# Mixer of a transformer layer: more PSUM banks for two stages, half of the projections moved ahead of the turns, and three waits narrowed

**Profiler page.** The page is one execution under the profiler, slowest core; times in us unless marked ns, Lnnn a source line. Parts: engine busy times, 40 slices in busy tenths (PEclk is TensorE's granted clock), DMA queues, the critical chain, the costliest instruction groups (busy, mean ns, idle before and its releaser), DMA issues.

```text
span 3075.6 us, 37846 instructions
## 1 busy us (share of the span) xinstructions
PE 2924.8 (95%) x13559; PEld 2335.8 (76%) x13559; DVE 1518.2 (49%) x2649; ACT 1214.9 (40%) x1851; POOL 1157.9 (38%) x598
## 2 busy tenths in 40 slices
PE   9999999888999999999999988899999998997997
PEld 7888887657788888888888765778888877775665
DVE  4441455455654413444145545574441689457665
ACT  4332233656343322433222365534332252535553
POOL 4444352421354443544444342145444342112221
PEclk9999999999999999999999999999999999999998
DMA  4333232102423332233323210232333222116995
GB/s 154 94 100 103 86 120 83 52 18 62 130 82 95 96 110 82 83 99 102 104 76 120 83 52 18 79 120 87 92 104 103 76 69 62 35 62 222 345 353 201
DMA packets 118573, 324.13 MB, mean 105 GB/s; under 512 B 12464, under 2 KB 48688, under 8 KB 117936
## 3 DMA queue, kind: packets, MB, share of 16 engines
q1 hardware_dynamic: 109024, 305.17, 30.7%
q10 hardware_dynamic: 2800, 8.91, 0.8%
q0 software_dynamic: 6624, 8.41, 0.8%
HBM read 313.52 MB, written 24.64 MB: 110 GB/s over the span
## 4 chain that ended last, share of the span: by engine, by line
PE 79%; DVE 11%; ACT 4%; DMA 3%; issue 3%; POOL 1%; DVEq 0%; SPq 0%; ACTq 0%; another core or an unknown queue 0%; POOLq 0%
PE ps L429 19%; PE ps L432 19%; PE ps L430 19%; PE ps L464 4%; PE ps L1031 2%; DMA mraw<-in_w 2%; PE ps L2096 2%; PE ps L929 1%; DVE cacc L2399 1%; PE ps L572 1%; PE ps L2082 1%; PE ps L2084 1%; PE ps L2083 1%; PE ps L1855 1%; PE ps L491 1%
## 5 line engine op out<-in xcount | busy, mean ns | idle before, releaser
L2835 POOL TENSOR_TENSOR wlo<-raw,whi 128x1024 fp32r<-128x1024 f32 (+1 forms) x368 | 952.2, 2588 | 1456.7 <-ACT whi L627 1456.6
L627 ACT ACTIVATE whi<-raw 128x1024 fp32r<-128x1024 f32 (+1 forms) x368 | 409.4, 1112 | 727.6 <-PE ps L432 656.2
L429 PE MATMUL ps<-xlo,whi 128*128 128x512 f32 x1704 | 667.2, 392 | 6.7 <-DVE sg L1408 4.5
L430 PE MATMUL ps<-xhi,wlo 128*128 128x512 f32 x1704 | 664.8, 390 | 0.0
L432 PE MATMUL ps<-xhi,whi 128*128 128x512 f32 x1704 | 420.8, 389 | 0.0
L429 PEld LDWEIGHTS ps<-xlo,whi 128*128 128x128 f32 x1704 | 321.0, 188 | 75.9 <-POOL wlo L2835 7.0
L430 PEld LDWEIGHTS ps<-xhi,wlo 128*128 128x128 f32 x1704 | 321.0, 188 | 66.2
L432 PEld LDWEIGHTS ps<-xhi,whi 128*128 128x128 f32 x1704 | 319.9, 188 | 66.4
L429 PE MATMUL ps<-hlo,whi 128*128 128x512 f32 x704 | 277.3, 394 | 0.0
L430 PE MATMUL ps<-hhi,wlo 128*128 128x512 f32 x704 | 275.5, 391 | 0.0
L759 DVE SCALAR_TENSOR_TENSOR xa<-ps,xa 128x512 f32<-128x512 f32 x48 | 33.1, 689 | 367.2 <-PE ps L432 367.2
(11 more groups left out here) (617 smaller groups left out, 4854.2 us busy)
## 6 DMA issues: line engine op xcount, KB each, us to landing
raw<-in_gu SPq DMA_DIRECT2D x176, 512.0 KB, 3.5
raw<-in_mix SPq DMA_DIRECT2D x96, 512.0 KB, 3.6
mraw<-in_w SPq DMA_DIRECT2D x23, 2048.0 KB, 13.0
raw<-in_dn SPq DMA_DIRECT2D x64, 704.0 KB, 4.0
mdraw<-in_w SPq DMA_DIRECT2D x23, 1024.0 KB, 13.9
raw<-in_w SPq DMA_DIRECT2D x32, 512.0 KB, 3.5
gate_rows<-tails SPq DMA_DIRECT2D x32, 256.0 KB, 4.3
sgmn<-gate_rows SPq DMA_DIRECT2D x16, 512.0 KB, 4.2
```

What stands on the lines that cost most here:

```text
L429: nc.tensor.matmul(out, whi[:, slot, cols], rlo, start=first and t == 0, stop=False)
L430: nc.tensor.matmul(out, wlo[:, slot, cols], rhi, start=False, stop=False)
L627: nc.scalar.activation(whi[:, s, 0:n], raw[:, r, 0:n], ACT.Copy).then_inc(hi_done, 1)
L2835: nc.gpsimd.tensor_tensor(wlo[:, s, 0:n], raw[:, r, 0:n], whi[:, s, 0:n].bitcast(F32), ALU.subtract).then_inc(w_ready, 1)
```

**Starting point.**

- median of 3 runs: 3088.51 us (3078.47 to 3090.74)
- profiled execution: 3077.43 us, its span 3075.6 us
- TensorE busy: 2924.8 us, 95%
- VectorE busy: 1518.2 us, 49%
- ScalarE, GpSimd busy: 1214.9 us, 1157.9 us
- DMA, mean over the span: 105 GB/s
- chain that ended last: PE 79%, DVE 11%, ACT 4%, DMA 3%

**Reference program.**

```python
def token_mixer(x, ...):
    c_q, c_kv, k_pe, q_n, kv_n, g_n, gate_m, gate_n = jnp.split(x @ w_in, offsets, axis=-1)
    q = (rms_norm(c_q, q_norm_g) @ w_uq).reshape(B, T, MLA_HEADS, MLA_NOPE + MLA_ROPE)
    kv = (rms_norm(c_kv, kv_norm_g) @ w_ukv).reshape(B, T, MLA_HEADS, MLA_NOPE + MLA_V)
    ...
    o_m = mla_attention(q_nope, q_pe, k_nope, k_pe, v_m).reshape(B, T, MLA_HEADS * MLA_V)
    ...
    o_n = nsa_attention(qn, k_c, kvs[:, :, 1], k_s, kvs[:, :, 3], k_w, kvs[:, :, 5], gates, ...)
    y = jax.nn.sigmoid(gate_m) * (o_m @ w_proj_mla) + jax.nn.sigmoid(gate_n) * (o_n @ w_proj_nsa)
    return y @ w_out

def first_block(x, ...):
    for l in range(DEPTH):          # 2
        x = layer_norm(ALPHA * x + 0.5 * swiglu(x, ...), ln_f1_g[l], ln_f1_b[l])
        x = layer_norm(ALPHA * x + token_mixer(x, ...), ln_mix_g[l], ln_mix_b[l])
        x = layer_norm(ALPHA * x + 0.5 * swiglu(x, ...), ln_f2_g[l], ln_f2_b[l])
    return x
```

**Modification.** Input tiles take the banks 0, 1, 3, 4 in turn; latent tiles take six banks in turn. Tile j of the input waits for tile j-4 to be emptied, latent tile n for tile n-6. The compressed scores of query tile qt wait for qt-2, not qt-1. The wait for the finished compressed output moves from ahead of the sparse attention to its first value product. The sparse halves of projections 0 and 1 go ahead of and behind the transposes, and the banks of the projections are 0, 1 (sparse half) and 6, 7 (latent half); the first latent half waits for each split tile by itself. The first two output tiles run as a pair: seven of eight slices of each, then the last slice of each. The idle products at the sync point write another bank.

```diff
                 if kt == 0:
                     pe.wait_ge(S["pthi_ready"], 4 * G + 4)
+                    if G == 0:
+                        pe.wait_ge(S["qs_used"], QT)
...
+    MLA_BANK = (0, 1, 4, 5, 2, 3)
...
             elif j >= 2:
-                pe_x_block(pe, L, G_MIX, 0, j, j % 2, j + 1)
+                pe_x_block(pe, L, G_MIX, 0, j, UP_BANK[j % 4], j - 1 if j >= 4 else None)
...
         pe.wait_ge(S["sig_ready"], 1)
+        pe.wait_ge(S["tile_free"], 2 + 12)
...
         def scores(qt):
-            if qt:
-                pe.wait_ge(S["cmp_scored"], qt)
+            if qt >= 2:
+                pe.wait_ge(S["cmp_scored"], qt - 1)
...
-        pe.wait_ge(S["qs_used"], QT)
         pe.wait_ge(S["qklo_ready"], 6)
         pe_nsa(pe, L)
...
-            out = ps[t % 2][:]
+            out = ps[MLA_BANK[n % 6]][:]
...
-            elif n % 2 == 0:
-                pe.wait_ge(S["tile_free"], T_UQ + 2 + n // 2)
-            else:
-                pe.wait_ge(S["tile_moved"], n // 2)
+            elif n >= 6 and n % 2 == 0:
+                pe.wait_ge(S["tile_free"], T_UQ + 2 + n // 2 - 2)
+            elif n >= 6:
+                pe.wait_ge(S["tile_moved"], n // 2 - 2)
...
         pe_units_whole(pe, mla_units, nsa_bank, p_mla, s_ring, head, feed)
+        def half(m, s_, ready=None):
+            return products(proj_bank(m, s_), [((G_PROJ + m) % 4, kk, othi[:, kk, :], otlo[:, kk, :])
+                                               for kk in range(4 * s_, 4 * s_ + 4)], ready=ready)
+
+        pe.wait_ge(S["mix_used"], 2)
+        pe.wait_ge(S["v_ready"], 4)
+        pe.wait_ge(gate_raw, L * N_GATES + (N_GATES - 1))
+        pe.wait_ge(w_ready, L * G_LAYER + (G_PROJ + 1 + 2))
+        half(0, 1)
         pe.wait_ge(S["o_used"], 8)
         pe.wait_ge(S["o_whole"], 1)
         for t in range(4):
             for qt in range(QT):
                 ins = nc.tensor.transpose(ps[2 + t][:, qt * P:(qt + 1) * P], o_mla[:, qt, t * P:(t + 1) * P], ident)
             ins.then_inc(S["aux_ready"], 1)
-        with pe.Fori(0, 2) as i:
-            for m in range(4):
-                pe.wait_ge(S["mix_used"], i * 4 + (m + 1))
-                b0 = 4 * ((m + 1) % 2)
-                pe.wait_ge(w_ready, L * G_LAYER + i * 4 + (G_PROJ + m + 1 + 2))
-                for s_ in (1, 0):
-                    pe.wait_ge(S["v_ready"], 8 - 4 * s_)
-                    ins = products(ps[b0 + 2 + s_][:], [((G_PROJ + m) % 4, kk, othi[:, kk, :],
-                                                         otlo[:, kk, :]) for kk in range(4 * s_, 4 * s_ + 4)])
-                ins.then_inc(w_free, 1)
-        for j in range(KT):
-            pe_x_block(pe, L, G_OUT, 0, j, j % 2, T_OUT + j + 1, x=(yhi, ylo),
-                       ready=(lambda k: pe.wait_ge(S["mix_used"], k + 3)) if j == 0 else None)
+        pe.wait_ge(gate_raw, L * N_GATES + N_GATES)
+        pe.wait_ge(w_ready, L * G_LAYER + (G_PROJ + 2 + 2))
+        half(1, 1)
+        for m in range(KT):
+            pe.wait_ge(S["mix_used"], m + 1)
+            if m >= 2:
+                pe.wait_ge(w_ready, L * G_LAYER + (G_PROJ + m + 1 + 2))
+                half(m, 1)
+            half(m, 0, (lambda t: pe.wait_ge(S["v_ready"], 5 + t)) if m == 0 else None).then_inc(w_free, 1)
+        pe_out_pair(pe, L)
+        for j in range(2, KT):
+            pe_x_block(pe, L, G_OUT, 0, j, j % 2, T_OUT + j + 1, x=(yhi, ylo))
             if j == 4:
                 pe_shift(pe)
+
+    def pe_out_pair(pe, L):
+
+        def add(j, k):
+            w_hi, w_lo = (w[:, (G_OUT + j) % 4, k * P:k * P + P] for w in (whi, wlo))
+            nc.tensor.matmul(ps[j][:], w_hi, ylo[:, k, :], start=k == 0, stop=False)
+            nc.tensor.matmul(ps[j][:], w_lo, yhi[:, k, :], start=False, stop=False)
+            return nc.tensor.matmul(ps[j][:], w_hi, yhi[:, k, :], start=False, stop=k == KT - 1)
+        for j in range(2):
+            pe.wait_ge(w_ready, L * G_LAYER + (G_OUT + j + 1 + 2))
+            pe.wait_ge(S["tile_free"], T_OUT + j + 1)
+            if j == 0:
+                pe.wait_ge(S["mix_used"], 2 + KT - 1)
+            else:
+                pe.wait_ge(S["y_own"], 4 * (KT - 1) + 2)
+            for k in range(KT - 1):
+                add(j, k)
+        pe.wait_ge(S["mix_used"], 2 + KT)
+        for j in range(2):
+            add(j, KT - 1).then_inc(w_free, 1)
+
+    def proj_bank(m, s_):
+
+        return ps[(m % 2) if s_ else 6 + m % 2][:]
...
-        dve.sem_inc(S["mix_used"], 2)
         with dve.Fori(0, 2) as i:
             for m in range(4):
                 dve.wait_ge(S["gate_ready"], i * 4 + (m + 1))
                 block_done(dve, L, G_PROJ + m, i)
-                b0, a, b = 4 * ((m + 1) % 2), sgmn[:, m % 2, 0, :], sgmn[:, m % 2, 1, :]
-                nc.vector.tensor_tensor(a, a, ps[b0 + 2][:], ALU.mult).then_inc(S["y_own"], 1)
-                nc.vector.tensor_tensor(b, b, ps[b0 + 3][:], ALU.mult).then_inc(S["y_own"], 1)
+                a, b = sgmn[:, m % 2, 0, :], sgmn[:, m % 2, 1, :]
+                nc.vector.tensor_tensor(a, a, proj_bank(m, 0), ALU.mult).then_inc(S["y_own"], 1)
+                nc.vector.tensor_tensor(b, b, proj_bank(m, 1), ALU.mult).then_inc(S["y_own"], 1)
...
-            sync_point(pe, "pe", lambda: pe_idle(8))
+            sync_point(pe, "pe", lambda: pe_idle(8, ps[7]))
```

More of the change, by code:

```diff
@@ L1344, in move @@
             mla_tile_done(act, L, n)
-            out = ps[1][:]
+            out = ps[MLA_BANK[n % 6]][:]
             if kind == "v":
@@ L1427, in dve_mixer @@
             block_done(dve, L, G_MIX + j)
-            b = ps[j % 2]
+            b = ps[UP_BANK[j % 4]]
             if j == 0:
@@ L1586, in dve_mixer @@
             mla_tile_done(dve, L, n)
-            out = ps[0][:]
+            out = ps[MLA_BANK[n % 6]][:]
             if kind == "pe":
@@ L1637, in finish_mla @@
             dve.wait_ge(S["o_used"], h + 1)
+        dve.sem_inc(S["mix_used"], 2)
         for x in range(2):
```

**Predicted.** The prediction took TensorE, busy 95% of the span, to bound the kernel. Its terms, 2.8 + 2.3 + 5 + 6 = 16 us a layer, 32 in both, were cut to about 30 off: 3058 us, range 3043 to 3073.

**Effect.** Change in run time: -1.5%.

The kernel after takes 3037.58 us (median of 4 runs, 3035.64 to 3040.29), against 3088.85 us for the kernel before (4 runs, 3078.47 to 3090.74). The ratio on record is 0.9853, 95% interval 0.9829 to 0.9878; the two medians alone would give 0.9834. Later, beside the first four experiments, 25 more runs of the kernel before had a median of 3080.0 us (3072.22 to 3100.08), and beside the last two, 3 runs had 3081.11 us (3077.54 to 3096.18). So the gain is 51 us by the runs beside it and 42 us by the 25 later ones. The two profiled executions have spans of 3075.6 and 3035.1 us.

The account below looks back on a forecast made before the run.

Parts of the forecast that it names:

- the likeliest case: Whole kernel: 3058 us, about 30 us off; faster by over 0.5% was given chance 0.85.
- a forecast sum of 32: Both mixers: savings of 2.8 + 2.3 + 5 + 6 = 16 us a layer, 32 in both.
- Input tiles: First product stage: with four banks the third tile's 2.8 us wait for VectorE to empty a bank goes.
- VectorE's own chain paces this stretch, so part comes back as later waits: Compressed branch: of the two narrowed waits, 2.5 and 1.9 us, only 2.3 of 4.4 us is gained.
- Latent tiles: Latent stage: six banks let TensorE run through at full clock, saving 3.75 us idle and 1.7 us clock, counted 5 us.
- Turns, projections and output tiles: End of the mixer: sparse halves fill idle time around the transposes and paired output tiles remove waits; about 6 us together.
- Its first block starts some 3 us earlier, not 6: Projections: VectorE paces the eight blocks, about 5.6 us each against 5.5 on TensorE, so its start gains only 3 us.
- what the forecast gave their pair: Output tiles: running the first two as a pair takes the last 2.7 us of waits for ylo.
- The strongest way to no gain: Latent tiles and projections: VectorE's 2.78 us adds pace both, waits return one stage later, time stays near 3086 us.

Follow-up runs that it names:

- the first four experiments: Full change without projection and output-tile edits: 0.9867; kernel before with only six latent banks: 0.9961, only four input banks: 0.9972, only two narrowed waits: 0.9954.
- the last two: Full change with gate stores and loads ahead of weight loads: 3035.78 us; full change with four pairs of projection banks: 3031.41 us.

**Why the prediction was right in direction and near in its sum, and wrong in where the time came from.**

The forecast was 3058 us (3043 to 3073), a gain of about 30 us. Measured were 3037.58 us, a ratio of 0.9853 (0.9829 to 0.9878): faster, as forecast, by more than the likeliest case, with the median 5 us under the range. The main cause is that three stretches ahead of the turns lost waits of TensorE, and with them part of the time at a slow clock: the input tiles, the gates with the compressed branch, and the latent tiles. With the projections and output tiles put back as they were, the kernel still took 3041.46 us (ratio 0.9867), and its two mixers had 902.3 us against 941.1 us before. In the profiled executions the full change shortened the mixers by 34.9 us, against a forecast sum of 32. That the sum came close is luck, since two terms were too small and one was too large:

- **Input tiles: forecast 2.8 us a layer; measured 3.4 and 4.0.** Right. With this edit alone the stretch fell by 2.7 and 3.6 us.

- **Compressed branch: "VectorE's own chain paces this stretch, so part comes back as later waits", 2.3 us a layer.** This step failed. With the two waits narrowed alone, the stretches up to the first latent tile were 9.4 us shorter in layer 1 and 4.8 us in layer 2. TensorE's idle time up to the first sparse score fell from 5.9 to 1.4 us in both layers, the whole 4.4 us of the two waits (the second, 1.9 us, is for the compressed output, which the forecast calls the sparse one), and the next wait for VectorE (`pt_cmp`) stayed at 1.4 us. VectorE's chain ran under gate products of some 5.5 us each and had slack; the wait of the second scores was a wait on a bank that they don't use. The rest is the clock, which the forecast left out here, and it is not all behind the removed waits. Before, TensorE stood 2.54 us at these scores in both layers. In layer 1 the first gate products after it stood 0.43 us apart, in layer 2 0.23 us:

```profile
491.99 1.41 PE L1191 MATMUL ps<-kcc,q_nsa 128*128 128x64 f32 x8 [2.54 <-DVE p_cmp L1515]
493.15 0.77 PE L464 MATMUL ps<-xlo,whi 128*128 128x512 f32 x1
493.73 0.63 PE L464 MATMUL ps<-xhi,wlo 128*128 128x512 f32 x1
494.15 0.63 PE L464 MATMUL ps<-xlo,whi 128*128 128x512 f32 x1
...
1715.65 1.10 PE L1191 MATMUL ps<-kcc,q_nsa 128*128 128x64 f32 x8 [2.54 <-DVE p_cmp L1515]
1716.56 0.48 PE L464 MATMUL ps<-xlo,whi 128*128 128x512 f32 x1
1716.88 0.39 PE L464 MATMUL ps<-xhi,wlo 128*128 128x512 f32 x1
1717.11 0.40 PE L464 MATMUL ps<-xlo,whi 128*128 128x512 f32 x1
```

  Cut at the end of that wait, the stretch up to the first sparse score looks so before, layer 1 and then layer 2 (length, busy us and counts by engine, granted clock, DMA share, GB/s):

```profile
472.95:491.99 19.04, 16.50 (x72) 13.20 (x72) 7.51 (x28) 10.52 (x11) 4.73 (x2) 0.84 0.17 46
491.99:533.43 41.44, 38.13 (x188) 31.78 (x189) 29.24 (x57) 10.61 (x16) 14.13 (x5) 0.96 0.33 98
1699.42:1715.65 16.23, 13.69 (x73) 11.15 (x72) 7.51 (x28) 10.52 (x11) 4.76 (x2) 1.00 0.22 54
1715.65:1755.50 39.85, 36.54 (x189) 30.52 (x189) 29.25 (x57) 10.60 (x16) 14.13 (x5) 1.00 0.36 99
```

  Layer 1 was 4.4 us slower than layer 2 at the same idle time. Of that 1.6 us lie behind the wait, and 2.8 us ahead of it, at a clock of 0.84, where the narrowed waits do nothing. Why the clock is low at the start of the stretch in some mixers and not in others is open, so not all of the 7.7 us that layer 1 gained in the full change can be put down to it.

- **Latent tiles: the mechanism was right, the size of 5 us a layer was not.** It is 7.7 us, also with the six banks alone (29.2 to 21.5 us in both layers). The forecast took idle time (3.75 us) and clock (1.7 us) from a window of 24 us in the middle. Over the whole stretch of 29.2 us TensorE idled 6.8 us, of which 2.1 stay, and its busy time fell by 2.9 us. About half of that is the clock. In two of the experiments, whose latent tiles still had two banks, the clock here was 1.00 in layer 1, and the stretch took 27.8 us with the same idle time. This is the row of the kernel with new banks for the input tiles alone:

```profile
646.26:674.02 27.76, 20.98 (x72) 12.73 (x70) 16.22 (x23) 12.11 (x19) 4.75 (x2) 1.00 0.15 47
```

  So the clock was worth 1.4 us, the idle time 4.8 us, and 1.5 us more are busy time that six banks saved at the same clock, for which the forecast had no term. The Trainium skill, "Perfetto Trace Analysis", section "Matmul Optimizations", asks that all eight PSUM banks be used; the 7.7 us a layer for going from two banks to six agree.

- **Turns, projections and output tiles: "Its first block starts some 3 us earlier, not 6" and "Together about 6 us here".** This step failed. From the last value product to the last output product the kernel after takes 100.8 and 102.5 us, before 101.4 and 101.3, and without these edits 101.8 and 102.4. The output tiles gained about what the forecast gave their pair (47.5 to 45.5 and 45.7 us), but turns and projections got 1.3 and 3.0 us longer. Two things stood in the way. First, VectorE's first block needs the gates as well as the halves, and these come back from DRAM. It started 1.3 and 0.1 us earlier, not 3, and waited 2.35 and 4.69 us for ScalarE's sigmoid, which waited for the load. With the gate stores issued ahead of the weight loads the stretch to the first output product fell by 1.8 and 1.0 us. Second, the halves done ahead ran TensorE into the next wait: the third block needs the first block's banks, which VectorE holds until its `ylo` is done. TensorE stood 5.6 and 7.9 us there and restarted at half speed, so VectorE then idled 3.9 and 4.2 us. With four pairs of banks that stretch fell by 2.8 and 4.5 us, but 1.6 and 1.3 us came back at the last output slices, since VectorE and the gates set the end of the projections.

- **The strongest way to no gain, that VectorE's 2.78 us adds pace latent tiles and projections and the waits come back one stage later,** came true in the projections and nowhere else. There the add is not VectorE's own pace either: it took 0.69 us in the blocks where no split of weights by GpSimd ran under it, as the section on the hardware tells.

The rest of the measured difference (51 us by the runs beside it, 42 us by the 25 later ones) is not shown to come from the change. After the mixers lies 1000.4 us of work in the profiled execution before and 994.3 us after, with the same instructions, and in the six experiments this part ranges from 992.4 to 1016.1 us. The longest has a long stretch at a low clock. For the kernel with the input tiles alone, 100 us windows in this part:

```profile
2572.30:2672.30 100.00, 88.77 (x413) 68.94 (x411) 60.38 (x156) 37.85 (x88) 20.19 (x8) 0.86 0.15 48
2672.30:2772.30 100.00, 96.27 (x426) 78.64 (x426) 50.62 (x122) 35.17 (x62) 12.36 (x5) 0.77 0.11 38
```

and the same two for the kernel with the waits narrowed alone, which has 993.4 us there:

```profile
2562.40:2662.40 100.00, 86.34 (x444) 66.81 (x442) 62.62 (x163) 44.97 (x99) 20.43 (x8) 0.95 0.16 48
2662.40:2762.40 100.00, 90.91 (x485) 73.20 (x484) 59.04 (x140) 33.45 (x61) 15.30 (x8) 0.98 0.14 48
```

The first kernel gets through fewer products in the same time, at a mean clock of 0.77 against 0.98. Why one execution gets the low clock and another doesn't is open.

**What to carry to other kernels.**

Count what a wait costs over its whole stage: the idle time and the slow products after it; where two engines emptied two banks in turn, six banks gave back both. Before a gain is put down to the clock behind a wait, cut the stage at that wait and see where the clock was low. Before a product is moved ahead, list all that its consumer waits for, data from DRAM and their place in an in-order queue too, and look for the next bank that the faster engine will run into. A narrowed wait paid in full here because the engine that held it had slack behind it; the next wait for the same engine, unchanged at 1.4 us, tells that.

**What the runs showed of the hardware.**

- A standing of TensorE of 2.54 us was followed by products 0.43 us apart in one layer and 0.23 us apart in the other, in one execution of the kernel before. The stretch from there to the first sparse score, 188 and 189 instructions, took 41.4 us at a granted clock of 0.96 in the first case and 39.9 us at 1.00 in the second.
- VectorE's `yhi` copy took 0.43 us in most blocks of the kernel after and 2.33 us in block 0, and the add of two SBUF tensors 0.69 or 2.5 to 2.8 us. In block 0 GpSimd split two weight blocks in a row at that time, from 748.78 for 5.11 us:

```profile
748.78 5.11 POOL L2871 TENSOR_TENSOR wlo<-raw,whi 128x1024 fp32r<-128x1024 f32 x2 [10.41 <-ACT whi L627]
```

  The Trainium skill, "SBUF — State Buffer", section "SBUF: two separate sides", says that a GpSimd instruction, and a VectorE one with two SBUF inputs or in a two-port mode, takes a port pair that both engines share for the whole instruction, while the other waits. The two long operations under the two splits agree. So do all eight traces: of the 384 operations there that write the sum, `yhi` or `ylo`, each that took over 1 us lay at least 1.08 us under a GpSimd split, and each of the others (0.70 us or less) at most 0.52 us. No run here took the splits away.
- Executions of the kernel before spread by 28 us (3072.22 to 3100.08). In the eight profiled executions, one of each kernel, the part after the mixers, which no edit touched, took 992.4 to 1016.1 us, and a stretch of the longest ran at a granted clock of 0.77 against 0.98. That the 28 us have the same source is not shown.
